# Hybrid encoder block on eight cores: 17 weight slots instead of 15, with the maps and the scan moved into storage that is dead by then, the `ga` panels ahead of the `wa` panels, and the output turned ahead of its norm with the last slab loaded in quarters

## The edit

It has four parts; the arithmetic and the number of bytes loaded stay the same.

1. **Slots.** `SLOTS_C` becomes 5, 17 slots in all. Two of `ring_c`, `a_wide`, `z_wide` and `yx` take slabs: the first three from the end of the inverses (`cross2`), `z_wide` from the last of `maps`, `yx` from scan step 4. For this the maps, the rows of the own query, its decayed copy and the step maps move into `k_t`, `h_tok`, `q_conv`, `q_sq`, `junk` and `yx`. `own_qk`, which reads the keys in `k_t`, therefore moves ahead of the first `maps`, and two waits move with it (`own_qk` waits for the inverse instead of a map, `own_q` waits for the maps).
2. **Order of jobs.** `ga` comes ahead of `wa`; the gate is multiplied in at the copy of `wa`.
3. **Last slab.** The last 1 MB is issued as four transfers of [128, 512], each with its own semaphore, and PE waits for each quarter ahead of its panel.
4. **The end.** PE transposes each half as soon as it is added (`hadd_s`), DVE multiplies it by `g_final` into `mixed`, and when 1/root is there it is put on a 64x64 diagonal, spread over the partitions by one matmul with `ones`, and multiplied in by DVE in two halves.

A wait for the end of a reciprocal on DVE (`link` in `log_decays`) and dropped semaphores are left out below.

```diff
-for _w, _n in (("wa", 2), ("ga", 2), ("gd", 2), ("pp", 2), ("wd", 2), ("wo", 2), ("f1", D_FF // PW), ("f2", 2), ("pg", 2)):
+for _w, _n in (("ga", 2), ("wa", 2), ("gd", 2), ("pp", 2), ("wd", 2), ("wo", 2), ("f1", D_FF // PW), ("f2", 2), ("pg", 2)):
...
-    for step in (("maps", 0), ("maps", OWN_MAPS), ("maps", 1), ("own_qk",), ("rows",), ("maps", 2), ("own_q",),
+    for step in (("own_qk",), ("maps", 0), ("maps", OWN_MAPS), ("maps", 1), ("rows",), ("maps", 2), ("own_q",),
...
-SLOTS_A, SLOTS_B, SLOTS_C = 5, 7, 3
+SLOTS_A, SLOTS_B, SLOTS_C = 5, 7, 5
...
-FREE_FROM += [(SCHEDULE.index(("links", NB - 1)), SLOTS_A + SLOTS_B + i, "links") for i in range(SLOTS_C - 1)]
-FREE_FROM += [(SCHEDULE.index(("step", 4)), SLOTS - 1, "scan")]
+FREE_FROM += [(SCHEDULE.index(("cross2", GROUPS - 1)), SLOTS_A + SLOTS_B + i, "inverse") for i in range(3)]
+FREE_FROM += [(SCHEDULE.index(("maps", NB - 1)), SLOTS - 2, "maps"), (SCHEDULE.index(("step", 4)), SLOTS - 1, "scan")]
...
-        own_diag_lin, own_rows_lin = (c_lin[:, i * HP:(i + 1) * HP] for i in (2, 3))
-        w_map = [by_head(c_lin, i) for i in (0, 1, 5, 6)]
-        u_back, w_back = by_head(z_lin[:, A_N:], 0), by_head(c_lin, 4)
-        step_map = [None, *(by_head(a_lin, i) for i in range(4)), *(by_head(yx_lin, NB - 2 + i) for i in range(2))]
-        own_q_lin, own_q = z_lin[:, 0:HP], [by_head(z_lin, d, C) for d in range(DIRS)]
+        late_slots = (ring_c[:, 0], ring_c[:, 1], a_lin, z_lin, yx_lin)
...
+        own_diag_lin, own_rows_lin = kept_lin, h_tok[:]
+        w_map = [by_head(k_lin, i) for i in range(NB)]
+        u_back, w_back = by_head(q_conv[:].rearrange("p e h n -> p (e h n)"), 0), by_head(yx_lin, 0)
+        step_map = [None, *(by_head(yx_lin, i) for i in range(4)), by_head(k_lin, 2), by_head(h_tok, 0)]
+        own_q_lin, own_q = k_lin[:, 0:HP], [by_head(k_lin, d, C) for d in range(DIRS)]
...
-                elif by == "links":
-                    sp.wait_ge(link_s, NB - 1)
-                    sp.wait_ge(oq_s, 1)
+                elif by == "inverse":
+                    sp.wait_ge(trix_s, GROUPS)
+                elif by == "maps":
+                    sp.wait_ge(maps_s, NB + 1)
...
-                sp.dma_start(slab(s), stream[s]).then_inc(slab_s[SLOT[s]], 16)
+                if s == LOADS[-1]:
+                    for i in range(KS):
+                        at = slice(i * PW, (i + 1) * PW)
+                        sp.dma_start(slab(s)[:, at], stream[s][:, at]).then_inc([*last_s, slab_s[SLOT[s]]][i], 16)
+                else:
+                    sp.dma_start(slab(s), stream[s]).then_inc(slab_s[SLOT[s]], 16)
...
             def final():
+                for c in range(2):
+                    pe.wait_ge(hadd_s, c + 1)
+                    for i in (2 * c, 2 * c + 1):
+                        last = nc.tensor.transpose(extra[:, 2 + c, i * P:(i + 1) * P], fin_tok[:, i * P:(i + 1) * P], ident)
+                    last.then_inc(fturn_s, 1)
                 pe.wait_ge(hsq_s, 4)
...
                 pe.wait_ge(fdiag_s, 1)
-                for i in range(H):
-                    last = mm(extra[:, 2, i * P:(i + 1) * P], fin_tok[:, i * P:(i + 1) * P], diag_tok, start=True, stop=True)
-                last.then_inc(fturn_s, 1)
+                mm(extra[:, 1, 0:C], ones[0:C, :], rstd_tok, start=True, stop=True).then_inc(rstd_s, 1)
```

More of the change, by code:

```diff
@@ L465, in encoder_block @@
         slab_s = [sem(f"slab_landed{i}") for i in range(SLOTS)]
+        last_s = [sem(f"last_quarter_landed{i}") for i in range(KS - 1)]
         ones_s, out_s = sem("ones_made"), sem("out_stored")
@@ L474, in encoder_block @@
         tok_s, kcopy_s, vcopy_s, ksq_s = (sem(n) for n in ("kv_turned", "k_copied", "v_copied", "k_squared"))
-        ba_s, bac_s, bexp_s, beta_s, aexp_s, abs_s, exp_s, g_s = (sem(n) for n in (
-            "small_done", "small_copied", "beta_exp", "beta_made", "a_exp", "alpha_abs", "alpha_exp", "gate_made"))
+        ba_s, bac_s, bexp_s, aexp_s, abs_s, exp_s, g_s = (sem(n) for n in (
+            "small_done", "small_copied", "beta_exp", "a_exp", "alpha_abs", "alpha_exp", "gate_made"))
         gsum_s, ecol_s, ksum_s, kroot_s = (sem(n) for n in ("gate_summed", "decay_columns", "k_sq_made", "k_root"))
@@ L483, in encoder_block @@
             "ident32_made", "seed_made", "level_made", "decayed_keys_made"))
-        gx_s, coef_s, kdec_s = (by_group(n) for n in ("gates_spread", "factors_spread", "decay_factors"))
+        gx_s = by_group("gates_spread")
         scol_s, trix_s, ownx_s = sem("scan_columns_made"), sem("scan_inverse"), sem("own_inverse")
@@ L521, in slab @@
                 return ring_b[:, r - SLOTS_A]
-            return ring_c[:, r - SLOTS_A - SLOTS_B] if r < SLOTS - 1 else a_wide_slot
+            return late_slots[r - SLOTS_A - SLOTS_B]
         def wait_slab(eng, s):
@@ L924, in own_q_ @@
                 pe.wait_ge(oqk_s, DIRS)
+                pe.wait_ge(wmap_s, 2)
                 for d, w in ((0, w_map[0]), (1, w_back)):
@@ L981, in weights @@
                 s, at = AT_SLAB[t, k]
-                if at == 0:
+                if s == LOADS[-1] and at < KS - 1:
+                    pe.wait_ge(last_s[at], 16)
+                elif at == (KS - 1 if s == LOADS[-1] else 0):
                     wait_slab(pe, s)
@@ L1741, in evac @@
                 what = JOBS[j][0][0]
-                if what == "ga":
-                    wait_direct(dve, "ga")
+                if what == "wa":
+                    wait_direct(dve, "wa")
                     V.tensor_tensor(mixed_tok, mixed_tok, sig_tok, ALU.mult).then_inc(gated_s, 1)
@@ L1768, in final, with scaled @@
             def final():
+                def scaled(c):
+                    dve.wait_ge(fturn_s, c + 1)
+                    at = slice(2 * c, 2 * c + 2)
+                    gains = small_cols(C_GFIN, KD).rearrange("p (e i) -> p i e", e=2)
+                    return V.tensor_tensor(by_block(mixed[:])[:, at], extra[:, 2 + c, :].rearrange("p (i e n) -> p i e n", i=H, e=2)
+                                           [:, at], over(gains[:, at], C), ALU.mult)
+                scaled(0)
                 dve.wait_ge(fsum_s, 1)
@@ L1771, in final @@
                 V.tensor_scalar(x, extra[:, 0, 1:2], 1.0 / D, EPS, ALU.mult, ALU.add).then_inc(fvar_s, 1)
+                scaled(1)
                 dve.wait_ge(froot_s, 1)
                 link(rsqrt_steps(x, root, q, to))
-                V.tensor_scalar(diag_tok, ident, to, None, ALU.mult).then_inc(fdiag_s, 1)
-                dve.wait_ge(fturn_s, 1)
-                turned_out = extra[:, 2, :].rearrange("p (i e n) -> p i e n", i=H, e=2)
+                V.tensor_scalar(rstd_tok, ident[0:C, 0:C], to[0:C], None, ALU.mult).then_inc(fdiag_s, 1)
+                dve.wait_ge(rstd_s, 2)
                 for i in range(2):
-                    V.tensor_tensor(tiles(out_sb, i), turned_out[:, :, i], over(small_cols(C_GFIN + i * H, H), C), ALU.mult)\
-                        .then_inc(done_s, 1)
+                    V.tensor_tensor(tiles(out_sb, i), tiles(mixed, i), extra[:, 1, 0:C].unsqueeze(1).broadcast_to([P, H, C]),
+                                    ALU.mult).then_inc(done_s, 1)
             parts = {"two_parts": two_parts, "square": square, "first_split": first_split, "roots": roots,
```

12 lines of the change are left out of this document (6 added, 6 removed).

## The program it belongs to

```python
n = rms_norm(h, g_mix)
proj = n @ w_in                      # b, c, x | q, k, v | z | beta, alpha | gate_a, gate_dn
y_a = c_a * dwconv3(b_a * x_a)                                   # branch A, width 512
q, k, v = silu(dwconv3(qkv)); q, k = l2_norm(q) * dk**-0.5, l2_norm(k)
o = gated_delta(q, k, v, g_f, beta_f) + flip(gated_delta(flip(q, k, v), g_b, beta_b))   # 4 heads of 128
y_dn = rms_norm(o, g_dn_norm) * silu(z)                          # branch B, width 512
h = h + (sigmoid(gate_a) * (y_a @ w_a_out) + sigmoid(gate_dn) * (y_dn @ w_dn_out)) @ w_o
h = h + square(relu(rms_norm(h, g_ffn) @ w_ff1)) @ w_ff2         # d_ff = 4096
h = h + sigmoid(rms_norm(h, g_ple) @ w_ple_gate) * (p @ w_ple_proj)
return rms_norm(h, g_final)
```

## Baseline

| what | value |
|---|---|
| time, median of 3 runs | 321.68 us (320.12 to 322.52) |
| profiled execution, its own time | 319.72 us |
| its span on the slowest core (core 1) | 317.9 us |
| spans of the eight cores | 307.1 to 317.9 us |
| PE busy | 275.2 us (87%) |
| DVE, ACT busy | 122.9 us (39%), 101.7 us (32%) |
| DMA | 74.41 MB, mean 234 GB/s |

### Its profile

One profiled execution on the slowest core, in us unless ns is written; L12 is line 12 of the kernel. 1 busy time (PEld: TensorE's weight loads), 2 busy tenths in 40 slices (PEclk: granted clock), 3 DMA queues, 4 the chain that ended last, 5 costly groups with the idle time before them and its releaser, 6 DMA issues.

```text
span 317.9 us, 5789 instructions; the slowest of 8 cores (307.1 to 317.9 us)
## 1 busy us (share of the span) xinstructions
PE 275.2 (87%) x2482; PEld 170.3 (54%) x2482; DVE 122.9 (39%) x273; ACT 101.7 (32%) x226; POOL 8.7 (3%) x19
## 2 busy tenths in 40 slices
PE   0589999999987999998799999979799999767753
PEld 0588897999963555646536556634333333212212
DVE  0875758598865225142102564222210000000232
ACT  2852759916243142815011301410111110000151
POOL 0000003000010000002200000000000000000000
PEclk9997999999977999999759999999999999999995
DMA  7999340041309999849306699999999999999800
GB/s 185 272 328 334 120 134 1 2 132 55 81 7 296 320 321 343 316 174 324 161 0 264 266 273 281 328 332 347 316 332 337 329 349 337 335 347 343 299 7 33
DMA packets 11402, 74.41 MB, mean 234 GB/s; under 512 B 1264, under 2 KB 1904, under 8 KB 2928
## 3 DMA queue, kind: packets, MB, share of 16 engines
q1 hardware_dynamic: 11376, 74.03, 70.3%
HBM read 73.77 MB, written 0.26 MB: 233 GB/s over the span
## 4 chain that ended last, share of the span: by engine, by line
PE 59%; DMA 14%; DVE 13%; ACT 7%; issue 4%; SPq 1%; DVEq 0%; ACTq 0%
PE dense L1005 28%; DMA ring_b<-stream 10%; PE extra L800 5%; DMA xn<-x_in 4%; PE extra L858 3%; PE dense L732 3%; PE dense L733 2%; PE dense L734 2%; PE extra L904 2%; PE extra L832 2%; PE dense L1021 2%; PE dense L1046 2%; DVE a_wide L1609 1%; ACT junk L1146 1%; PE extra L745 1%
## 5 line engine op out<-in xcount | busy, mean ns | idle before, releaser
L732 PE MATMUL dense<-n_hi,kv_hi 128*128 128x264 f32 x128 | 40.8, 318 | 12.4 <-DVE kv_lo L1383 11.6
L733 PE MATMUL dense<-n_lo,kv_hi 128*128 128x264 f32 x128 | 38.2, 298 | 0.0
L734 PE MATMUL dense<-n_hi,kv_lo 128*128 128x264 f32 x128 | 38.2, 298 | 0.0
L1005 PE MATMUL dense<-ring_b,k_t 128*64 128x512 f32 x96 | 32.7, 597 | 2.5 <-DMA ring_b<-stream 1.4
L732 PEld LDWEIGHTS dense<-n_hi,kv_hi 128*128 128x128 f32 x128 | 26.0, 203 | 13.3 <-DVE kv_lo L1383 11.6
L733 PEld LDWEIGHTS dense<-n_lo,kv_hi 128*128 128x128 f32 x128 | 26.1, 204 | 0.2 <-issue 0.2
L734 PEld LDWEIGHTS dense<-n_hi,kv_lo 128*128 128x128 f32 x128 | 25.9, 203 | 0.0
L1005 PE MATMUL dense<-ring_a,n_own 128*64 128x512 f32 x80 | 25.6, 635 | 0.3 <-ACT conv_t L1279 0.3
L1005 PE MATMUL dense<-ring_a,k_t 128*64 128x512 f32 x72 | 24.8, 594 | 1.0 <-issue 1.0
L1005 PE MATMUL dense<-ring_a,k_tok 128*64 128x512 f32 x48 | 18.7, 599 | 6.3 <-DMA ring_a<-stream 6.3
L1005 PE MATMUL dense<-ring_b,k_tok 128*64 128x512 f32 x56 | 21.8, 596 | 0.0
(11 more groups left out here) (292 smaller groups left out, 447.1 us busy)
## 6 DMA issues: line engine op xcount, KB each, us to landing
ring_b<-stream SPq DMA_DIRECT2D x30, 1024.0 KB, 12.9
ring_a<-stream SPq DMA_DIRECT2D x28, 1024.0 KB, 14.6
ring_c<-stream SPq DMA_DIRECT2D x6, 1024.0 KB, 16.3
xn<-x_in SPq DMA_DIRECT2D x4, 528.0 KB, 10.5
a_wide<-stream SPq DMA_DIRECT2D x2, 1024.0 KB, 16.1
ring_a<-stream SPq DMA_DIRECT2D x2, 512.0 KB, 9.0
masks<-masks_in SPq DMA_DIRECT2D x1, 800.0 KB, 17.2
h_t<-x_own SPq DMA_DIRECT2D x1, 256.0 KB, 17.1
```

The lines of the kernel that those rows point to most:

```text
L732: mm(o, kv_hi[:, i % 2, w], n_hi[:, k, t], start=first_k, stop=False)
L733: mm(o, kv_hi[:, i % 2, w], n_lo[:, k, t], start=False, stop=False)
L734: last = mm(o, kv_lo[:, i % 2, w], n_hi[:, k, t], start=False, stop=last_k)
L1005: last = mm(dense[half(e), j % 2, :], x, weights(*at), start=k == 0, stop=last_unit)
```

## On the chip

The edit saved 6.1% of the run time.

The changed kernel is faster: its time over that of the kernel before is **0.9391** (95% interval 0.9326 to 0.9455), which is 302.2 us on a median of 321.83; the runs compared took 301.69 and 302.28 us. Run again in a second series, beside the experiments, it stood at **0.9653** (0.9605 to 0.9702), 306.7 against 317.7 us. So the sign is firm, the size is not: the two intervals do not overlap, so neither holds what differs from one series to the next. The size depends on which core is the slowest, to which the explanation comes back.

A forecast was written before the change was run, and what follows sets the result against it. The prediction took the load stream, held up behind PE's stop at `ya`, as the bound. `pg` ending 18.9 us earlier plus 1.5 at the end made 20.4 off 319.72, or 301 us on the median; range 297 to 308.5.

The forecast's parts named there:

- Order: Maps to `links`: with `ga` ahead, PE loses neither the stop at `ya` nor its clock; `links` begins 9.1 us earlier.
- I take 9.1, since every row of core 2 has it: Gain up to `links`, bounded by 3.05 (only the stop goes) and 9.1 us; the upper bound was taken.
- From `links` to the end of the scan the order is as before, so I carry the 9.1 through.: From `links` through the scan, PE keeps the 9.1 us, so `wd`'s slots come free at 205.2 instead of 214.32.
- the clock falls somewhere else: Rival: lower clock elsewhere in maps or scan for as long, PE 6.04 us later, 307 us; chance 0.12.
- Slots: Load stream: five late slots instead of two, 2.4 us wait at `wd`'s slots, last slab at 287.1, 16.6 us earlier.
- the 300 that the prediction had named: Sign in the profile after: the load stream's slices behind the middle stand at 300 GB/s or more.
- the moved storage costs nothing: Moving the maps into `k_t`, `h_tok` and the rest costs between 0 and a few tenths of a us on PE.
- Slower: Rival: eight streams share memory at 273 GB/s, 330 us; slower than before from 291 GB/s down; chance 0.03.
- PE is 5.5 us ahead, so the stream stays the bound.: Dense tail: PE through f2 and `pg` at 283.1 plus a pause, 5.5 us ahead of the stream's 288.6.
- Quarters: Last slab: PE starts on the first quarter 2.36 us before the last lands; `pg` ends at 288.6 instead of 307.49.
- End: Behind `pg`: one small matmul (0.35 us) replaces 2.09, less transposes 0.05 and second scaling 0.2; 1.5 us less.

The follow-up runs named there:

- short fill: Changed kernel with 2 matmuls ahead of `o_turn` and 1 ahead of `wd`'s first unit, in the pauses where PE stands; ratio to the kernel before 0.9428.
- 18 slots: Changed kernel with one slot more, in the storage of `v_tok`, free when the scan's last matmuls have read it; ratio to the kernel before 0.9461.
- quarters in mid-stream: Changed kernel with an eighteenth slot, 5 and 3 matmuls in the pauses around `wd`, and f2's last slab also in quarters; ratio to the kernel before 0.9525.
- slots alone: Changed kernel with `wa` ahead of `ga` again, the last slab whole and the old end; ratio to the kernel before 0.9921.
- `own_qk` first: Kernel before with only `own_qk` moved ahead of the maps, and the waits that go with it; ratio to the kernel before 1.0002.

## Review

### Why the prediction was right, and where not

Core 1 by the prediction's own steps, before and after: stage to `links` 38.49 to 29.31 (9.2 less; predicted 9.1), `links` to the last landing 125.95 to 120.04 (5.9 less; predicted 16.6 - 9.1 = 7.5), landing to `pg`'s end 3.81 to 1.86 (1.95 less; 2.36), from there to the end 10.43 to 9.00 (1.4 less; 1.5). That is 18.5 us. The span fell by 20.0, close to the 20.4 forecast, only because this execution entered the stage 1.6 us earlier, which is no work of the change: that part of the hit is luck.

- **Order.** Right in mechanism and on core 1. The step that failed is "I take 9.1, since every row of core 2 has it", taken as the gain of the chip: cores 2 and 6, which had kept their clock, gained 3 us there, the eight in the mean 6.4 (35.9 to 29.5).
- **"From `links` to the end of the scan the order is as before, so I carry the 9.1 through."** It holds to `wd`'s start; there the clock fell on all eight cores, and `wd` took 1.4 to 1.7 us longer than 3.65. The rival "the clock falls somewhere else" came true on a smaller scale, at a place it did not name (1.7 us instead of 6.04). The short fill shows it.
- **Slots.** `wd`'s slots were issued at 205.26 and landed at 211.37 (205.2 and 211.7), the last slab at 287.01 (287.1); the stream kept 3.13 us a slab over the 19 slabs from 144.60 to 204.06. Two deviations cancel in these moments, the earlier entry and the slower `wd`; the wait of the stream there was 4.2 us instead of 2.4. In the slice of the span from 201 to 209 this wait left 133 GB/s, under the 300 that the prediction had named as the least for these slices; ahead of it a slab took 3.13 us, so the rate was not the reason. That the moved storage costs nothing is true only under the new order: 2.4 us under the old one. In the rival "Slower" the rate below which the kernel loses comes out at 286 GB/s (the last slab at 303.67 + 3.9, over 44 slabs), not 291.
- **"PE is 5.5 us ahead, so the stream stays the bound."** The conclusion holds (18 slots moved the last landing by 3.5 us and the end with it), the margin does not. f2 cannot run ahead of its own last slab (landed 274.91), so it ended at 278.60 instead of the 275.4 that 247.6 + 27.8 gives; the turn and a pause of 1.02 us follow, and `pg` took 7.9 us instead of 7.0. On core 1 PE went through `pg` without waiting for the quarters, on core 0 it waited for the first: the margin is about nil, not 5.5 us.
- **Quarters.** The four landed at 285.06, 285.74, 286.37 and 287.01, 0.63 to 0.68 us apart. The mechanism is right, the term was mis-sized: the first is 1.95 us ahead of the last, not 2.36. The Trainium skill ("DMA: Bandwidth & Descriptors", "Rules for kernel authors") asks for at least 1 MiB a DMA for the full rate; the quarters of the last slab show no loss against it, as they came at 3.08 us a MB with the slab ahead of them, against 3.13 before. For the quarters in mid-stream, 0.7 us later, it is not settled.
- **End.** 7.35 to 5.92 us from `pg`'s end to the last scaling. Two misses nearly cancel: the one small matmul took 0.70, outside its bounds of 0.1 to 0.6, and the second scaling and the transposes, for which 0.25 was set aside, added nothing to the chain. The stated bounds of the sum, 1.1 to 1.75, are also narrower than its parts give (0.8 to 2.0).
- **The size.** 302.2 was forecast as 301, inside the range; the second comparison, 0.9653, would be 310.5 on the same median, outside it. The kernel's time is that of the slowest of eight cores. In the kernel before it stood 5.6 us above the mean core in the profiled run and 3.7 to 5.3 in the series since, in the changed kernel 1.9 and then 4.4. The prediction followed the slowest core of the kernel before step by step and left open which is slowest after; the mean core moved by 14.0 us and then 11.7. That spread (stage entry, a fall of the clock on one core) belonged in the range.

### What to carry to other kernels

Read a change on the mean core and from marks inside the kernel as well as on the slowest core, whose entry and clock differ from execution to execution. When storage is freed for more buffers, ask which step must move for it and whether the present order hides that step: here the slots alone were worth 2.0 us and with the right order 4.2. A pause that costs clock can be filled with useless work of just its length; too much of it gives the gain back.

### What was not expected of the hardware

- `wd` after two pauses of 1.18 and 0.63 us: 3.65 us on seven of eight cores before, 5.07 or 5.35 on all eight after and on seven of eight in the second series; two matmuls in the first pause and one in the second give 3.85 on 16 cores of 16. Whether these pauses cost the clock goes with what happened in the maps: it fell at `wd` on 4 of 24 cores in the three kernels that stop at `ya` (before, slots alone, `own_qk` first), and on 41 of 56 in the seven that do not stop there or fill the stop (and leave `wd`'s pauses as they are). Why is not shown.
- Four loads of 256 KB at the end of a full queue cost nothing: with the slab ahead of them they took 6.15 us for 2 MB (280.86 to 287.01), 3.08 us a slab, against 3.13 for whole slabs.
